# Feed-forward with split-precision matmuls: VectorE's order of work around the first down projection

### What is the reference?

```python
D_MODEL, SEQ, DEC_BATCH, DEC_SEQ, D_FF = 1024, 512, 8, 4, 2816

def swiglu(h, w_gate, w_up, w_down):
    return (jax.nn.silu(h @ w_gate) * (h @ w_up)) @ w_down

# in each layer, j = 0 before the mixer and 1 behind it
x = x + 0.5 * rmsnorm(swiglu(rmsnorm(x, g_pre), w_gate[i, j], w_up[i, j], w_down[i, j]), g_post)
```

### What was edited?

In each feed-forward block VectorE now splits only two of the four channel tiles of quarter 0 (`low_quarter(0, slice(0, 2))`) right behind `difference(2)`, and evicts all four results of the first down step (step 4); then come `difference(3)`, the other two tiles of quarter 0, quarter 1, and the four evictions of step 5; then quarters 2 and 3 and the rest as it was. On ScalarE `high_quarter(0)` goes ahead of `high_difference(2)`, whose count the waits follow. The semaphore totals grow by one, as quarter 0's low part is now two instructions.

```diff
-        H_LO = [0, None, 20, 40, 60, 76]
+        H_LO = [0, None, 21, 42, 63, 79]
...
             def low_difference(r, n):
-                pool.wait_ge(h_hi, H_HI[r] + 16 + n + 1)
+                pool.wait_ge(h_hi, H_HI[r] + 16 + n + 1 + (n == 2))
...
-                pe.wait_ge(h_lo, H_LO[r] + 20)
+                pe.wait_ge(h_lo, H_LO[r] + 21)
...
+                high_quarter(0)
                 high_difference(2)
-                high_quarter(0)
...
-                def low_quarter(n):
-                    ks, hf = ((slice(0, HK4), 0), (slice(0, HK4), 1), (slice(HK4, KT), 1), (slice(HK4, KT), 0))[n]
+                def low_quarter(n, ks=None):
+                    part, hf = ((slice(0, HK4), 0), (slice(0, HK4), 1), (slice(HK4, KT), 1), (slice(HK4, KT), 0))[n]
+                    ks = ks or part
                     src = tf[:, 1] if n == 1 else y[:, ks, cols(hf)]
-                    dve.wait_ge(h_hi, H_HI[r] + 19 + n + 1)
+                    dve.wait_ge(h_hi, H_HI[r] + 19 + n + (n > 0))
...
                 difference(2, b22, b12)
+                low_quarter(0, slice(0, 2))
+                dve.wait_ge(h_lo, H_LO[r] + 17)
+                for m in range(2):
+                    for hf in range(2):
+                        evict(steps[4], m, hf)
                 dve.wait_ge(lo_pool, LOW_DIFFERENCES[3 * e + 1])
                 difference(3, b21, tf[:, 1])
-                low_quarter(0)
-                dve.wait_ge(h_lo, H_LO[r] + 17)
-                for hf in range(2):
-                    evict(steps[4], 0, hf)
+                low_quarter(0, slice(2, HK4))
                 low_quarter(1)
-                for hf in range(2):
-                    evict(steps[4], 1, hf)
+                dve.wait_ge(h_lo, H_LO[r] + 18)
+                for m in range(2):
+                    for hf in range(2):
+                        evict(steps[5], m, hf)
                 low_quarter(2)
                 low_quarter(3)
-                dve.wait_ge(h_lo, H_LO[r] + 20)
-                for step in steps[5:8]:
+                dve.wait_ge(h_lo, H_LO[r] + 21)
+                for step in steps[6:8]:
```

### Where does the old version spend its time?

The page is one execution under the profiler, slowest core; times in us unless marked ns, Lnnn a source line. Parts: engine busy times, 40 slices in busy tenths (PEclk is TensorE's granted clock), DMA queues, the critical chain, the costliest instruction groups (busy, mean ns, idle before and its releaser), DMA issues. The chain is left out here.

```text
span 2379.0 us, 45346 instructions
## 1 busy us (share of the span) xinstructions
PE 2260.6 (95%) x17755; PEld 2176.7 (91%) x17755; DVE 1587.7 (67%) x2915; ACT 1100.9 (46%) x2308; POOL 1088.8 (46%) x841
## 2 busy tenths in 40 slices
PE   7999999799999999999998799999998998999998
PEld 6999999599999999999997798888887988999998
DVE  5785585978585777856755666767565347776585
ACT  4443444444353454434446546565554335444353
POOL 2665653056565636656542013041223633665562
PEclk9999999799999999999998999999999998999999
DMA  3233323012424222333223244525445341332222
GB/s 127 81 94 103 107 74 119 22 54 90 124 89 125 90 76 74 100 97 110 78 73 92 74 121 114 143 74 146 127 132 168 117 154 45 98 104 87 95 85 78
DMA packets 298701, 235.61 MB, mean 99 GB/s; under 512 B 45531, under 2 KB 288884, under 8 KB 298203
## 3 DMA queue, kind: packets, MB, share of 16 engines
q1 hardware_dynamic: 298491, 232.72, 32.4%
HBM read 207.22 MB, written 27.93 MB: 99 GB/s over the span
## 5 line engine op out<-in xcount | busy, mean ns | idle before, releaser
L897 POOL TENSOR_TENSOR w_l<-raw,w_h 128x512 fp32r<-128x512 f32 (+1 forms) x424 | 527.4, 1264 | 312.2 <-ACT w_h L1631 312.1
L897 POOL TENSOR_TENSOR w_l<-wsum,w_h 128x512 fp32r<-128x512 f32 x216 | 332.0, 1545 | 366.3 <-ACT w_h L1631 366.3
L1152 PE MATMUL acc<-hid,w_h 128*128 128x272 f32 x2432 | 463.0, 289 | 12.2 <-DVE y L2245 12.2
L1631 ACT ACTIVATE w_h<-raw 128x512 fp32r<-128x512 f32 (+1 forms) x576 | 322.9, 585 | 170.7 <-PE acc L1152 113.2
L1152 PEld LDWEIGHTS acc<-hid,w_h 128*128 128x128 f32 x2432 | 384.7, 189 | 13.9 <-issue 13.9
L1152 PE MATMUL acc<-hid,w_l 128*128 128x272 f32 x1216 | 350.6, 288 | 0.0
L1631 ACT ACTIVATE w_h<-wsum 128x512 fp32r<-128x512 f32 x216 | 134.8, 624 | 259.9 <-DVE wsum L2182 244.0
L2247 DVE TENSOR_TENSOR y<-acc,y 128x272 f32<-128x272 f32 x192 | 84.7, 441 | 253.9 <-PE acc L1152 231.1
L1152 PEld LDWEIGHTS acc<-hid,w_l 128*128 128x128 f32 x1216 | 230.1, 189 | 0.0
L1342 PE MATMUL acc<-hhi,dhi 128*128 128x272 f32 (+1 forms) x1040 | 198.3, 312 | 25.6 <-DVE dlo L2520 10.4
L1681 ACT ACTIVATE hid<-hidf 128x272 fp32r<-128x272 f32 x176 | 75.2, 427 | 266.0 <-DVE hidf L2372 192.3
(11 more groups left out here) (344 smaller groups left out, 5974.7 us busy)
## 6 DMA issues: line engine op xcount, KB each, us to landing
raw<-in_w_ffn_gate_dram SPq DMA_DIRECT2D x44, 1024.0 KB, 5.4
raw<-in_w_ffn_up_dram SPq DMA_DIRECT2D x44, 1024.0 KB, 5.4
raw<-in_w_ffn_down_dram SPq DMA_DIRECT2D x48, 768.0 KB, 4.3
wraw<-in_dn_w_in_dram SPq DMA_DIRECT2D x48, 512.0 KB, 4.5
raw<-in_w_ffn_down_dram SPq DMA_DIRECT2D x16, 512.0 KB, 3.4
room<-in_state_delta_dram SPq DMA_DIRECT2D x16, 512.0 KB, 5.0
out_delta_sample_dram<-room SPq DMA_DIRECT2D x16, 512.0 KB, 5.8
wraw<-in_dn_w_out_dram SPq DMA_DIRECT2D x16, 512.0 KB, 4.0
```

Of the source, the lines that this page charges most:

```text
L897: pool.tensor_tensor(w_l[o % RING][:, 0:n, :], source(step, i), w_h[o % RING][:, 0:n, :].bitcast(F), ALU.subtract)\
L1152: last = pe.matmul(acc[m][:, hf, 0:HT], w[o % RING][:, k % HK4, :], hid[:, k, z, cols(hf)], start=(k == 0 and j == 0), stop=(k == step.til ...
L1631: act.activation(w_h[o % RING][:, 0:n, :], source(step, i), ACT.Copy).then_inc(op_hi, 1)
```

### What were the times without the change?

| | before |
|---|---|
| median of 3 runs | 2381.29 us (2379.91 to 2381.45) |
| profiled execution, its own time | 2381.05 us |
| span of the profiled execution | 2379.0 us |
| TensorE matmul busy | 2260.6 us (95%) |
| TensorE weight load busy | 2176.7 us (91%) |
| VectorE busy | 1587.7 us (67%) |
| ScalarE busy | 1100.9 us (46%) |
| GpSimd busy | 1088.8 us (46%) |
| mean granted TensorE clock | 0.977 of full speed |

### What did the forecast say?

TensorE was taken to bound the kernel, standing still for step 4's first eviction. About 4.1 us a block, 16 us in all, less about 2.5 us given back, made 2367.5 us; range 2363 to 2376 us.

### Did it help?

The edit saved 0.59% of the run time.

The changed kernel takes 2365.01 us (median of 4 runs, 2362.22 to 2370.35) beside 2381.37 us for the kernel before in the same comparison (4 runs, 2379.91 to 2384.03): a ratio of 0.9941 with a 95% interval of 0.9925 to 0.9956. The profiled executions span 2362.0 and 2379.0 us.

The account below looks back on a forecast made before the run.

Parts of the forecast that it names:

- The bank is free in time: Step 4's evictions on VectorE: first bank free near 85.5 us, before TensorE asks, the others in time.
- a half low quarter of 0.8 us: VectorE, between the second difference (over at 84.28 us) and the copies: only half a low quarter, some 0.8 us.
- The saving of 16 us: TensorE behind step 4: wait and half clock should go, about 4.1 us a block, 16 us in all.
- four waits of 2.7 us: TensorE waiting for step 4's first bank to be evicted: about 2.7 us in each of the four blocks.
- half clock, 1.35 us: TensorE behind the wait: half clock for another 2.7 us, costing about 1.35 us more a block.
- What was given back: Later third difference, ScalarE and GpSimd work, weights for step 6 and chunk 1: about 2.5 us off the saving.
- No wait opened at steps 6 and 7: Strongest counter-case: GpSimd's late weights stop TensorE there for more than 4.1 us, ending near 2387 us; slower 0.05.
- GpSimd's four subtractions began about as late as forecast: GpSimd's subtractions, 9.21 us for four beside VectorE's quarters, begin near 90.6 us.
- the second, for which the wait was feared: Step 6's second weights, expected at 94.3 to 95.2 us: a wait of up to 0.8 us may open in a block.

Follow-up runs that it names:

- run 21: Not a run's label: in the kernel before, the second and the fourth block run 21 matmuls in the 3.3 us behind the wait.

### Why was the prediction right?

The main cause: TensorE no longer waits for VectorE to evict the first down step. In the kernel before it stood 12.2 us in seven waits, and ran on slowly for some time behind them; chunk 0's down steps take 112.2 us in the four blocks before and 95.5 us after, 16.7 us less. The kernel went from 2381.37 to 2365.01 us, 16.4 us less; 2367.5 us was forecast.

- The bank is free in time: the forecast put it 1.5 us ahead of step 5's demand, by a half low quarter of 0.8 us (a figure that its rows don't show) and copies of 0.4 us. Measured: a half quarter of 0.72 us, a copy of 0.44 us, and 1.5 us to spare. Splitting the quarter wasn't needed: with the whole one ahead of the copies the kernel took 2363.4 us (ratio 0.9929, 0.9903 to 0.9955), as the whole quarter takes 1.28 us there.
- What the forecast didn't see is why the quarter is short, and there its 0.8 us was lucky. The whole quarter took 2.75 us in the kernel before, issued beside GpSimd's subtraction for the last difference (85.41 to 87.97 us, the line below), and 1.28 us when it runs ahead of that subtraction. ScalarE's new order, rounding the quarter before the difference, makes that possible. With this order taken back the half quarter took 2.14 us, ended 0.58 us behind GpSimd's subtraction, TensorE waited 8.5 us and the kernel took 2374.2 us (ratio 0.998, 0.9963 to 0.9997); with this order alone, on the old order of VectorE, the quarter took 3.62 us, the wait stayed at 11.8 us and the ratio was 1.0005 (0.9992 to 1.0018). The Trainium skill, page SBUF — State Buffer, section Who interferes with whom, states that a VectorE instruction with two SBUF inputs and a GpSimd instruction that reads SBUF exclude each other, the later one blocking until the earlier is over. The traces agree: wherever in GpSimd's subtraction the quarter was issued, it ended 0.6 to 1.2 us behind it, somewhat less than it takes alone, while GpSimd's subtraction took 2.5 to 2.6 us each time. In the changed kernel it is the third difference that meets this subtraction, off TensorE's path: it takes 1.68 instead of 1.29 us and ends 1.14 us behind it (87.32 and 86.18 us).

```profile
85.41 2.56 POOL L902 TENSOR_TENSOR t_l<-tf,t_h 128x1088 fp32r<-128x1088 f32 x1 [6.00 <-ACT t_h L1685]
```

- The evictions of the second down step, to which the forecast gave no term, are needed too. With the first step's evictions moved alone, TensorE waited 3.8 us in each block one step later, at half clock behind it, and the kernel took 2390.0 us (ratio 1.0047, 1.0028 to 1.0066), more than before the change.
- The saving of 16 us was right as a sum (16.7 us), but in part by luck, since two of its terms were off and nearly made up for each other. The forecast charged four waits of 2.7 us, and half clock, 1.35 us, behind each of the four, from the records of one block. The waits came to 12.2 instead of 10.8 us, as a second one of 0.36 to 0.45 us for a later bank followed in three of the blocks. What was lost beside the waits came to 4.5 instead of 5.4 us: 1.5 and 1.7 us in the first and the third block, where the granted clock fell to 0.50, and 0.7 and 0.6 us in the second and the fourth, where it stayed at 1.00 and only the restart was slow.
- What was given back was 0.9 us, where about 2.5 us were forecast. No wait opened at steps 6 and 7, though it was close. GpSimd's four subtractions began about as late as forecast, 4.0 us behind step 4's end, and the first was over at 90.95 us, 0.1 us before TensorE came to step 6 at 91.06 us. But the four took 7.75 us together instead of 9.21: the second, for which the wait was feared, took 1.30 us, with VectorE's quarter 1 over by then (at 89.79 us). The small loss came in chunk 1 instead, where two waits for GpSimd's low parts of weights make 0.6 us.

```profile
89.07 1.88 POOL L897 TENSOR_TENSOR w_l<-raw,w_h 128x512 fp32r<-128x512 f32 x1 [2.90 <-ACT w_h L1631]
90.92 1.30 POOL L897 TENSOR_TENSOR w_l<-raw,w_h 128x512 fp32r<-128x512 f32 x1
```

The granted clock behind the wait, in the kernel before, by block (TensorE busy, weight loads, VectorE, ScalarE, GpSimd, then the clock):

```profile
89.70:93.00 3.30, 3.26 (x15) 3.29 (x16) 3.30 (x5) 1.71 (x3) 3.30 (x3) 0.55 0.00 0
537.50:540.80 3.30, 2.85 (x21) 2.67 (x22) 3.30 (x5) 1.63 (x3) 3.30 (x3) 1.00 0.00 0
924.00:925.50 1.50, 1.50 (x12) 1.50 (x12) 1.50 (x2) 1.50 (x3) 1.50 (x2) 1.00 0.00 0
925.50:928.80 3.30, 2.94 (x13) 2.68 (x13) 3.30 (x5) 0.18 (x1) 3.30 (x2) 0.50 0.18 29
2042.90:2046.20 3.30, 2.84 (x21) 2.67 (x22) 3.30 (x5) 1.69 (x3) 3.30 (x3) 1.00 0.00 0
```

The second and the fourth block run 21 matmuls in the 3.3 us behind the wait, and the first 15. In the third the wait ends at 924.00 us and the clock falls 1.5 us later: 12 matmuls run in that time and 13 in the 3.3 us behind it. Even so the first block's down steps last only 0.4 us longer than the second's (28.08 and 27.69 us), since its slower matmuls leave VectorE the time to free the later bank.

### What carries over to other kernels?

An eviction that a matmul waits for belongs ahead of any work that is needed later; but follow the next eviction as well, since one that is moved alone hands its delay to the next step (2390.0 instead of 2365.0 us here). Where VectorE's subtraction with two SBUF inputs stands on the path, look at which GpSimd instruction runs beside it: issued just before that one it takes its own time (0.72 or 1.28 us), issued during it the rest of GpSimd's as well (2.14 to 3.62 us), so the order of a third engine, ScalarE, can decide the wait. A penalty read from one block, as the half clock was here, is to be looked up in all before it is multiplied.

### What did the runs show of the hardware?

Whether TensorE's clock falls behind a wait was not the same for the same wait: of eight gaps of 3.0 us between matmuls (from one's start to the next one's, 2.7 us of it waiting), four in the kernel before and four in the one with ScalarE's order alone, four were followed by half clock (1.2 instead of 2.4 GHz), and in two of these four the clock was still 1.00 for the first 1.2 to 1.5 us of the work behind. Behind the four gaps of 2.4 us (2.1 us of waiting), in the changed kernel with ScalarE's order taken back, the granted clock was 1.00 each time, and within all four of the gaps of 4.1 us (3.8 us of waiting), with the first step's evictions moved alone, it fell and was 0.50 in at least the first 4.7 us of the work behind. Two of the blocks with the 2.4 us gap:

```profile
87.90:91.20 3.30, 3.30 (x27) 3.30 (x28) 2.76 (x6) 1.22 (x2) 0.00 (x0) 1.00 0.00 0
532.60:536.00 3.40, 3.40 (x27) 3.40 (x28) 2.85 (x6) 1.32 (x2) 0.00 (x0) 1.00 0.00 0
```

So a longer wait on this path cost more than its length: 4 x 3.8 us of waits made 25.9 us of the down steps' time, 4 x 2.1 us, which kept the clock, made 104.61 - 95.48 = 9.1 us.
